# The RWKV-7 recurrence of a hybrid decoder layer: turned inverse factors by one 128x128 transposition per head pair, products split by chunk and by head parity, another order of the jobs

## The chip, the cores and the metric

The kernel runs on one core of a Trainium2 chip. The metric is the device time of one execution in microseconds; lower is better. The kernel is one launch that computes a whole decoder layer for 2048 tokens of width 1024 in float32.

## What is computed

The layer projects the tokens, runs differential attention over one half of the columns and an RWKV-7 time mixing over the other, projects back, and adds a mixture of experts and a gated per-layer embedding. The change touches the recurrence of the time mixing alone. There are 8 heads of 64 columns:

```python
def rwkv7_scan(r, w, k, v, a, b):
    def step(state, inp):
        r_t, w_t, k_t, v_t, a_t, b_t = inp
        sa = jnp.einsum('bhvk,bhk->bhv', state, a_t)
        state = (state * w_t[:, :, None, :] + sa[..., None] * b_t[:, :, None, :]
                 + v_t[..., None] * k_t[:, :, None, :])
        y = jnp.einsum('bhvk,bhk->bhv', state, r_t)
        return state, y
...
    r = zr + (token_shift(zr) - zr) * mu_rkv[0]      # k and v alike
...
    kk = k * k_k.reshape(H, N).astype(f32)
    kk = kk * lax.rsqrt(jnp.maximum(jnp.sum(kk * kk, axis=-1, keepdims=True), 1e-24))
    k = k * (1.0 + (a - 1.0) * k_a.reshape(H, N).astype(f32))
    y = rwkv7_scan(r, decay, k, v, -kk, kk * a)
    mu = jnp.mean(y, axis=-1, keepdims=True)
    var = jnp.mean(jnp.square(y - mu), axis=-1, keepdims=True)
    y = ((y - mu) * lax.rsqrt(var + GN_EPS)).reshape(B, S, H * N)
    y = y * gn_w.astype(f32) + gn_b.astype(f32)
    bonus = jnp.sum(r * k * r_k.astype(f32), axis=-1, keepdims=True) * v
    y = y + bonus.reshape(B, S, H * N)
    return (y * g).astype(h.dtype)
```

## The kernel before

Phases follow one another: projection, attention, the recurrence (`phase_rwkv`, about 1300 to 1985 us of the span), output projection, experts, the per-layer gate. The recurrence goes through 16 tiles of 128 tokens, each two chunks of 64. Within a chunk the token-by-token recurrence is solved with the inverse T of a 64x64 triangular matrix for each head, built up in levels: G3 gives the first level, and each of levels 1 to 5 turns T into its transpose (`Tr`), multiplies with the masked matrix (`X`, from `AR1`), multiplies the turned T with that (`TX`), and copies a part of the product into T by a mask (`fill_T`). Halves "a" and "b" are the even and the odd heads, and a chunk is one half of the 128 partitions. In `Tr`, `X` and `TX` of before each 64x64 product reads the partitions of its chunk and writes the same ones.

The loop is software-pipelined by hand. Step i of `steps` (line 1072) holds three parts for different tiles: "main", the inverse of tile i; "tail", what is left of the tile ahead of it (`W`, `MN`, `RT`, `Y0`, `S0`, `S1`, `Ya`, `Yb`, the normalization and output of y); and "prep", the inputs of tile i + 1 (`rkv`, `kk0`, `kp`, `kkn`, `b`, `Kh`, `Rh`, `T0` to `T3`). One pass of the loop is two steps. Nothing schedules at run time: each engine has its list (`PE_JOBS`, `ACT_EV`, `DVE_EV`, `POOL_EV`, lines 1006 to 1017), runs it strictly in this order, and counts one semaphore up for each entry; others wait for that count.

- TensorE runs the jobs; the main ones go round six banks of PSUM, so that a job waits until the one six ahead has been read out.
- ScalarE reads out `Tr`, `X`, `W`, `Y0`, `D` and `T0` to `T3` (`evac`, line 1258), and computes exponentials and squares. `sqk` is the square of `kk0`, `sqy` that of the centred y, `Pex` an exponential of what GpSimd writes in `ex` (c_cum in the rows).
- VectorE fills T (line 1360), masks G1 and G2 (line 1364), computes `kp` (lines 1381 and 1383), `ssk` (1386, 1388), reads out MN (1392, 1394), `kkn` (1396), RT (1399), S0 and S1 (1404, 1408), Y (1419), the mean (`s1`, `yc`, to line 1429), `Ah`, `Bh`, `s2` (1431 to 1433), `bon` and `yn` (1436, 1437).
- GpSimd runs, in each step: `rkv` (three operations over 1536 columns), `kk0`, `rsk` (waits for `ssk`), `ex`, `b` (waits for `kkn`), `Kh`, `Rh`, `rk`, `T_init`, `rsy` (waits for `s2`), three operations on `yo` (the first, line 1225, waits for `yn`), `bv`, `out`; then `rkv` of the next step.

In the rows, line 1528 is G3, 1534 G1 and G2, 1538 Tr, 1542 X, 1546 TX, 1550 W, 1555 to 1557 MN, 1561 RT, 1565 and 1567 Y0, 1571 S0 and S1, 1576 Y, 1579 D, 1584 T0 to T3, 1600 TX of level 5, 1602 Tr5, 1515 cum. A 64x64 product of float32 stands in the trace as two records, a 128x128 transposition as one.

Of the kernel before, what the change touches and what calls it, by code (L numbers as in the profile page):

```python
# [1019 lines left out]
CHUNKS = (slice(0, CK), slice(CK, 2 * CK))  # L1020


def phase_rwkv(nc, t, ident):
# [1618 lines left out]
```

## Time and profile before

| | |
|---|---|
| median of 3 runs | 3677.48 us (3675.54 to 3686.17) |
| the profiled execution, its own time | 3677.04 us |
| its span, first to last instruction | 3675.3 us |
| TensorE busy (matmul) | 3268.1 us, 89% |
| VectorE, ScalarE, GpSimd busy | 37%, 27%, 24% |
| the recurrence | about 1300 to 1985 us |

The busy shares are means over phases with different limits, so the recurrence has to be read by itself. In the rows below times are microseconds; in a timeline the bracket at the end is how long the engine stood idle ahead of the row, and what ended that. A group of matmuls shows the time from its first start to its last end, and "xN" the records in it.

### The profile page before, as it was taken

Reading aid. Unit: us, or ns where it says so; the run is one execution under the profiler, and the core shown is the slowest. Engines: PE = TensorE matmul, PEld = TensorE weight load, DVE = VectorE, ACT = ScalarE, POOL = GpSimd, SP = SyncE. Lnnn points to the kernel's source line nnn. Section 1 sums busy time; section 2 is a strip of 40 time slices with the busy share of each in tenths; the row PEclk is TensorE's granted clock in tenths of the full one; section 3 lists DMA queues with packets and bytes.
Section 4 is the critical chain, followed back from the end, with each engine's and each line's share of the span. In section 5 each row is a group of like instructions: output and inputs, shape, how many; then the busy total and the mean of one; then the engine's idle time right before and its main releaser. Section 6 shows DMA issues by size and latency. Waiting matters only on the chain. (4 is left out here: it accounts for less than half of the span.)

```text
span 3675.3 us, 70085 instructions
## 1 busy us (share of the span) xinstructions
PE 3268.1 (89%) x26336; PEld 2299.8 (63%) x26337; DVE 1364.8 (37%) x2425; ACT 978.2 (27%) x2040; POOL 864.1 (24%) x1064
## 2 busy tenths in 40 slices
PE   7999999988998578888885996799999999998799
PEld 5767878856666367777774885444444444444687
DVE  4334751036777444454443334311111111111565
ACT  3331210026777433333332111000000000000332
POOL 1001320002241467767662000000000000000343
PEclk9999999999999789999998997799999999999899
DMA  5444356360000212211112666246857665772443
GB/s 161 166 169 166 133 191 232 141 175 25 8 15 7 84 48 73 76 60 60 60 37 88 211 219 234 104 183 238 313 201 258 252 256 209 260 261 112 149 146 114
DMA packets 229220, 541.66 MB, mean 147 GB/s; under 512 B 26192, under 2 KB 62160, under 8 KB 220784
## 3 DMA queue, kind: packets, MB, share of 16 engines
q1 hardware_dynamic: 210656, 471.48, 36.5%
q0 software_dynamic: 11552, 41.95, 3.3%
q10 hardware_dynamic: 6768, 24.64, 1.6%
q8 instruction: 193, 3.16, 0.4%
q14 instruction: 51, 0.42, 0.0%
HBM read 408.52 MB, written 129.51 MB: 146 GB/s over the span
## 5 line engine op out<-in xcount | busy, mean ns | idle before, releaser
L559 PE MATMUL p_z<-w_in_part,hn_split 128*128 128x512 f32 x2304 | 537.5, 394 | 8.5 <-DVE w_in_part L388 4.5
L559 PEld LDWEIGHTS p_z<-w_in_part,hn_split 128*128 128x128 f32 x2304 | 434.3, 190 | 99.7 <-issue 4.8
L2311 PE MATMUL pe_gate<-w_gate_sb,e_xT 128*128 x752 | 336.4, 601 | 15.8 <-DMA w_down_sb<-in_w_down_dram 10.9
L2321 PE MATMUL pe_y<-w_down_sb,e_hT 128*128 x752 | 330.6, 592 | 1.2 <-DVE e_hT L2254 1.2
L2311 PE MATMUL pe_up<-w_up_sb,e_xT 128*128 x752 | 330.4, 592 | 0.0
L2271 DVE TENSOR_TENSOR e_h<-e_silu,pe_up 128x512 f32<-128x512 f32 x47 | 32.3, 687 | 622.9 <-issue 484.1
L2311 PEld LDWEIGHTS pe_up<-w_up_sb,e_xT 128*128 128x128 f32 x752 | 142.9, 190 | 179.9 <-issue 179.9
L2311 PEld LDWEIGHTS pe_gate<-w_gate_sb,e_xT 128*128 128x128 f32 x752 | 141.0, 193 | 178.5 <-issue 178.5
L2321 PEld LDWEIGHTS pe_y<-w_down_sb,e_hT 128*128 128x128 f32 x752 | 139.2, 190 | 158.8 <-issue 158.8
L2199 POOL COPY e_idx<-row_tokens 128x1 uint32 (+1 forms) x48 | 8.8, 183 | 973.0 <-PE pe_xT L2284 914.1
L1665 PE MATMUL pd_out<-d_w_out_part,d_mixT 128*128 128x512 f32 x768 | 187.8, 400 | 11.9 <-DVE d_w_out_part L1658 11.9
L919 PE MATMUL p_scores<-kT_all,qT_all 64*128 64x512 f32 (+3 forms) x768 | 177.5, 517 | 14.3 <-DVE ident_half L827 13.9
L776 ACT ACTIVATE prob<-p_scores,neg_max 128x640 f32<-128x640 f32 (+5 forms) x240 | 176.8, 744 | 19.2 <-DVE neg_max L848 12.8
L1665 PE MATMUL pf_gate<-f_w_gate,f_hgT 128*128 128x512 f32 x768 | 179.5, 393 | 2.4 <-DVE f_hgT L1658 2.4
L1665 PEld LDWEIGHTS pd_out<-d_w_out_part,d_mixT 128*128 128x128 f32 x768 | 143.4, 190 | 44.1 <-issue 12.3
L1665 PEld LDWEIGHTS pf_gate<-f_w_gate,f_hgT 128*128 128x128 f32 x768 | 146.0, 190 | 33.4 <-DVE f_hgT L1658 2.8
L961 PE MATMUL p_o<-v_all,attnT 128*128 128x128 f32 x1088 | 152.7, 281 | 7.8 <-issue 6.4
L961 PEld LDWEIGHTS p_o<-v_all,attnT 128*128 128x128 f32 x1088 | 138.0, 196 | 11.2 <-issue 10.8
L2260 DVE COPY e_y<-pe_y 128x512 f32<-128x512 f32 x47 | 32.5, 692 | 300.4 <-PE pe_y L2321 300.4
L1360 DVE COPY_PREDICATED c_T<-c_levels,p_ring 128x256 f32<-128x256 int32 x160 | 68.6, 444 | 178.6 <-PE p_ring L1546 91.5
L2225 ACT COPY e_xT<-pe_xT 128x512 f32<-128x512 f32 x48 | 28.1, 586 | 394.9 <-PE pe_xT L2284 394.9
L569 PE MATMUL p_l<-lora_in,hnT 128*128 128x288 f32 x512 | 130.1, 413 | 2.8 <-DVE lora_in L426 2.7
(412 smaller groups left out, 5544.3 us busy)
## 6 DMA issues: line engine op xcount, KB each, us to landing
w_gate_sb<-in_w_gate_dram SPq DMA_DIRECT2D x32, 2048.0 KB, 11.5
w_up_sb<-in_w_up_dram SPq DMA_DIRECT2D x32, 2048.0 KB, 16.4
w_down_sb<-in_w_down_dram SPq DMA_DIRECT2D x32, 2048.0 KB, 22.1
hn_split<-s_hT SPq DMA_DIRECT2D x48, 1024.0 KB, 5.1
s_y<-e_y ACTq DMA_DIRECT2D x47, 512.0 KB, 8.9
s_hT<-hn_split SPq DMA_DIRECT2D x16, 1024.0 KB, 6.5
s_y<-d_zeros SPq DMA_DIRECT2D x16, 1024.0 KB, 6.5
s_zr<-z_stage SPq DMA_DIRECT2D x48, 256.0 KB, 2.0
```

The source lines that it names most:

```text
L559: last = nc.tensor.matmul(bank, hs[m % 3][:, a, k, :].bitcast(F32R), w_part(c, b)[:, k, :].bitcast(F32R), start=(k == 0 and a == b == 0), ...
L569: last = nc.tensor.matmul(pL[:, 0:R_ALL], hT[i % 2][:, k, 1 - shifted:P + 1 - shifted], wl[:, k, shifted, :], start=(k == 0 and not shifte ...
L776: nc.scalar.activation(prob[g % 2][m][:, EDGE[g][c]:EDGE[g][c + 1]], scores_of(n, W[g][c])[:, m, :], ACT.Exp, bias=nmax[g % 2][:, c, m:m + ...
L919: return nc.tensor.matmul(out[:, m, a:b], qT[r, h, ROW[g], :], kT[r, h, k0:k0 + (b - a) // P, :], start=True, stop=stop)
L961: last = nc.tensor.matmul(pO[:], aT[n % 2][:, b * P:(b + 1) * P], v[:, HEAD[g], kb, :], start=(kb == 0), stop=(kb == ROW[g]))
L1360: return nc.vector.copy_predicated(T[s][:, half(f), :], m, src)
L1665: last = nc.tensor.matmul(out, lhsT(a, k), rhs(b, k), start=(start and k == 0 and n == 0), stop=(stop and k == steps - 1 and n == len(PART ...
L2225: nc.scalar.copy(xT[:, 0:4, :], p_xT[:, 0, :].rearrange("p (k n) -> p k n", k=4)).then_inc(xT_a, 1)
L2260: nc.vector.tensor_copy(y[s][:, BANK:D], p_y[:, 1, :]).then_inc(y_half[1], 1)
L2271: nc.vector.tensor_tensor(h[:], sg[:], p_u[:], ALU.mult).then_inc(h_done, 1)
L2311: last = nc.tensor.matmul(bank[:], xT[:, k, :], w[:, bass.ds(slot, 1), k, :].rearrange("p o n -> p (o n)"), start=(k == 0), stop=(k == KD ...
L2321: last = nc.tensor.matmul(p_y[:, half, :], hT[:, k, :], wd[:, bass.ds(slot, 1), k, half * BANK:(half + 1) * BANK].rearrange("p o n -> p (o ...
```

## The change

- `Tr` of levels 0 to 4: 16 products with an identity of 64, in two jobs, become one job of four 128x128 transpositions, one for each pair of heads; both halves of T must be filled before it. The result goes to a new buffer `TP`, whose partitions are the columns of a head (by its parity), read out by one copy of 512 columns in place of two of 256.
- `X` is split by chunk: `Xa` is the first chunk of all 8 heads. It reads the partitions of a chunk and writes those of a head's parity, and waits for both halves of T.
- `TX` keeps its halves by head parity; it reads the partitions of the parity and writes those of the chunk. It waits for both jobs of X. Level 5 has two jobs of 8 products too, in place of one of 16.
- The lists of TensorE, ScalarE and VectorE have a new order; the turn through the banks is counted from the lists by `before_in_bank`, since there are now 44 main jobs and not a multiple of six. GpSimd's list is as it was.

```diff
+PE_JOBS = ["cum", "G3a", "G3b", "G1a", "G1b",
+           "Tr0", "X1a", "X1b", "Wa", "TX1a", "TX1b", "Wb",
+           "Tr1", "X2a", "X2b", "G2a", "G2b", "TX2a", "TX2b", "MN0", "MN1",
...
-ACT_EV = ["P", "cumsb", "Tr0a", "Tr0b", "Wa", "X1a", "X1b", "Wb", "sqk", "Tr1a", "Tr1b", "Pex", "X2a", "X2b", "Y0", "Tr2a", "Tr2b",
+ACT_EV = ["P", "cumsb", "Tr0", "X1a", "X1b", "Wa", "sqk", "Wb", "Tr1", "X2a", "X2b", "Pex", "Tr2", "X3a", "X3b", "Y0",
...
+def before_in_bank(name):
+
+    k = PE_JOBS.index(name)
+    for back, names in ((0, PE_JOBS[:k]), (1, PE_JOBS[k:])):
+        same = [other for other in names if bank_of(other) == bank_of(name)]
+        if same:
+            return same[-1], back
...
-        TT = two("c_TT", [P, HV, CK]); X = sb("c_X", [P, HV, CK])
+        TT = two("c_TT", [P, HV, CK]); TP = sb("c_TP", [P, 4, 2, CK]); X = sb("c_X", [P, 2, 4, CK])
...
-                def tr(level, f):
-                    evac(f"Tr{level}{f}", TT[s][:, half(f), :], narrow)
+                def tr(level):
+                    evac(f"Tr{level}", TP[:].rearrange("p j c n -> p (j c n)"))
...
-                ev("TX5", lambda: nc.vector.copy_predicated(T[s][:], lv[:, 5, :].unsqueeze(1).broadcast_to([P, HV, CK]),
-                                                            bank("TX5").rearrange("p (h n) -> p h n", h=HV)), (PE, "TX5"))
...
-                def tr(level, f):
-                    chunked(f"Tr{level}{f}", hs_of(f), lambda b, h, r: nc.tensor.matmul(cols(b, h // 2, CK), T[s][r, h, :], i64[r, :], start=True, stop=True),
-                            (DV, ("G3" if level == 0 else f"TX{level}") + f, 0))
+                def tr(level):
+
+                    def make(b):
+                        for p in range(4):
+                            last = nc.tensor.transpose(b[:, p * P:(p + 1) * P], T[s][:, 2 * p:2 * p + 2, :].rearrange("p h n -> p (h n)"), ident[:])
+                        return last
+                    job(f"Tr{level}", make, (DV, "G3b" if level == 0 else f"TX{level}b", 0))
 
                 def x_(level, f):
-                    chunked(f"X{level}{f}", hs_of(f), lambda b, h, r: nc.tensor.matmul(cols(b, h // 2, CK), AR1[s][r, h, 0, :], T[s][r, h, :], start=True, stop=True),
-                            (DV, ("G1" if level == 1 else f"TX{level - 1}") + f, 0))
+                    r = CHUNKS[AB.index(f)]
+                    each(f"X{level}{f}", range(HV), lambda b, h: nc.tensor.matmul(cols(b[at(h)], h // 2, CK), AR1[s][r, h, 0, :], T[s][r, h, :], start=True, stop=True),
+                         (DV, "G1b" if level == 1 else f"TX{level - 1}b", 0))
 
                 def tx(level, f):
-                    chunked(f"TX{level}{f}", hs_of(f), lambda b, h, r: nc.tensor.matmul(cols(b, h // 2, CK), TT[s][r, h, :], X[r, h, :], start=True, stop=True),
-                            (AC, f"X{level}{f}", 0), (AC, f"Tr{level - 1}{f}", 0))
+                    def make(b):
+                        for h in hs_of(f):
+                            for c, r in enumerate(CHUNKS):
+                                last = nc.tensor.matmul(cols(b[r], h // 2, CK), TP[at(h), h // 2, c, :], X[at(h), c, h // 2, :], start=True, stop=True)
+                        return last
+                    job(f"TX{level}{f}", make, (AC, f"X{level}b", 0), (AC, f"Tr{level - 1}", 0))
...
-                x_(4, "a"); x_(4, "b"); tx(4, "a"); tx(4, "b")
-                tr(4, "a"); t_(0); tr(4, "b"); t_(1)
-                x_(5, "a"); t_(2); x_(5, "b"); t_(3); 
...
+                level(1); w_("a"); filled(1); w_("b")
+                level(2); g12("G2", 3); filled(2); two_jobs(("MN0", "MN1"), mn, (AC, "Wb", 0))
+                level(3); two_jobs(("RT0", "RT1"), rt); filled(3); each("Y0", range(HV), y0); s_(0)
+                level(4); s_(1); two_jobs(("Ya", "Yb"), y_, (DV, "RT1", 0), (DV, "S0", 0)); filled(4)
+                chunked("D", range(HV), d_, (DV, "G2b", 0), (AC, "vcopy", 1)); job("pc", chunk_ends)
+                level(5); t_(0); t_(1); filled(5); t_(2); t_(3)
```

How this moves instructions, at three places. First TensorE, in a step of the loop, from TX of level 1 (before) and from `Wb` (after) to the first product of `MN`. Before:

```order
L1546 MATMUL p_ring<-c_X,c_TT 64x64 x8
L1464 REGISTER_ALU
L1546 MATMUL p_ring<-c_X,c_TT 64x64 x8
L1534 MATMUL p_ring<-c_cT 64x128 x16
L1464 REGISTER_ALU
L1538 MATMUL p_ring<-c_i,c_T 64x64 x8
L1464 REGISTER_ALU x2
L1538 MATMUL p_ring<-c_i,c_T 64x64 x8
L1555 MATMUL p_ring<-c_Bh,c_WU 64x64
L1556 MATMUL p_ring<-c_WU,c_Bh 64x64
```

and in the changed kernel, where L1563 is W, L1545 the transposition, L1551 X, L1538 G2, L1558 TX and L1568 MN:

```order
L1563 MATMUL p_ring<-c_AD,c_TT 64x128 x8
L1468 REGISTER_ALU x2
L1545 MATMUL p_ring<-ident,c_T 128x128 x4
L1551 MATMUL p_ring<-c_T,c_AR 64x64 x8
L1468 REGISTER_ALU
L1551 MATMUL p_ring<-c_T,c_AR 64x64 x8
L1538 MATMUL p_ring<-c_cT 64x128 x16
L1468 REGISTER_ALU
L1558 MATMUL p_ring<-c_X,c_TP 64x64 x16
L1568 MATMUL p_ring<-c_Bh,c_WU 64x64
```

What moved: `Tr1`, `X2`, `G2` and `TX2` now all stand ahead of `MN`; before, `X2` and `TX2` stood behind it.

Second ScalarE, the same stretch: `Wb` (before) or `Wa` (after), and what follows. Before:

```order
L1258 COPY c_WU<-p_ring 128x4x128
L1248 ISA
L1287 ACTIVATE c_sq<-c_kk 128x512
L1248 REGISTER_ALU
L1258 COPY c_TT<-p_ring 128x4x64
L1248 REGISTER_ALU
L1258 COPY c_TT<-p_ring 128x4x64
L1248 REGISTER_ALU
L1290 ACTIVATE c_Pex<-c_cum 128x512
```

After:

```order
L1272 COPY c_WU<-p_ring 128x4x128
L1262 ISA
L1299 ACTIVATE c_sq<-c_kk 128x512
L1262 REGISTER_ALU
L1272 COPY c_WU<-p_ring 128x4x128
L1262 REGISTER_ALU
L1272 COPY c_TP<-p_ring 128x512
L1262 REGISTER_ALU
L1272 COPY c_X<-p_ring 128x256
L1262 REGISTER_ALU
```

What moved: `sqk` (c_sq from c_kk, which waits for GpSimd's `kk0`) stood behind the copies of both halves of W; now it stands between them. `Pex`, which was ahead of the copies of X2, is now behind them.

Third VectorE, from the two halves of Y on. Before:

```order
L1419 TENSOR_TENSOR c_y<-p_ring,c_Y 128x4x64
L1346 REGISTER_ALU
L1419 TENSOR_TENSOR c_y<-p_ring,c_Y 128x4x64
L1424 TENSOR_REDUCE c_s<-c_y 128x8
L1426 TENSOR_SCALAR c_s<-c_s 128x8
L1429 TENSOR_TENSOR c_y<-c_y,c_s 128x512
```

After:

```order
L1426 TENSOR_TENSOR c_y<-p_ring,c_Y 128x4x64
L1353 REGISTER_ALU
L1426 TENSOR_TENSOR c_y<-p_ring,c_Y 128x4x64
L1353 REGISTER_ALU
L1367 COPY_PREDICATED c_T<-c_levels,p_ring 128x4x64
L1353 REGISTER_ALU
L1367 COPY_PREDICATED c_T<-c_levels,p_ring 128x4x64
L1433 TENSOR_REDUCE c_s<-c_y 128x8
L1435 TENSOR_SCALAR c_s<-c_s 128x8
```

What moved: the two fills of level 4 now stand ahead of the mean of y; before, they stood behind `s2`. The two fills of level 5 took their place.

## Rows read from the trace of the kernel before

**Rows 1.** The page, first part: engine, busy us, share of the span, instructions.

```profile
PE 3268.1 (89%) x26336; PEld 2299.8 (63%) x26337; DVE 1364.8 (37%) x2425; ACT 978.2 (27%) x2040; POOL 864.1 (24%) x1064
```

**Rows 2.** GpSimd in order of time: start us, length us, operation, count, idle before.

```profile
1602.15 1.27 POOL L1177 TENSOR_TENSOR c_kk<-c_rkv,c_kk 128x512 f32<-128x512 f32 x1 [0.16 <-issue]
1609.46 1.65 POOL L1177 TENSOR_TENSOR c_rsk<-c_ssk,c_consts 128x8 f32<-128x8 f32 x1 [6.04 <-DVE c_ssk L1388]
...
1629.36 1.27 POOL L1225 TENSOR_TENSOR c_yo<-c_y,c_gnw 128x512 f32<-128x512 f32 x1 [1.12 <-DVE c_y L1437]
...
1646.68 1.26 POOL L1177 TENSOR_TENSOR c_kk<-c_rkv,c_kk 128x512 f32<-128x512 f32 x1 [0.16 <-issue]
...
1669.62 1.28 POOL L1225 TENSOR_TENSOR c_yo<-c_y,c_gnw 128x512 f32<-128x512 f32 x1 [1.05 <-DVE c_y L1437]
...
1686.91 1.27 POOL L1177 TENSOR_TENSOR c_kk<-c_rkv,c_kk 128x512 f32<-128x512 f32 x1 [0.16 <-issue]
```

**Rows 3.** The same view: the first and the fourteenth start of line 1225.

```profile
1373.86 1.27 POOL L1225 TENSOR_TENSOR c_yo<-c_y,c_gnw 128x512 f32<-128x512 f32 x1 [0.97 <-DVE c_y L1437]
...
1929.39 1.27 POOL L1225 TENSOR_TENSOR c_yo<-c_y,c_gnw 128x512 f32<-128x512 f32 x1 [2.23 <-DVE c_y L1437]
```

**Rows 4.** Waits of ScalarE from 1300 to 1985 us: total us, times, longest.

```profile
ACT c_Pex L1290 <- POOL c_cum L1177: 68.9, 15, 5.2
...
ACT c_sq L1287 <- POOL c_kk L1177: 32.1, 8, 5.4
```

**Rows 5.** ScalarE in order of time, one step, columns as in rows 2.

```profile
1647.97 0.63 ACT L1287 ACTIVATE c_sq<-c_kk 128x512 f32<-128x512 f32 x1 [3.51 <-POOL c_kk L1177]
...
1653.81 0.63 ACT L1258 COPY c_X<-p_ring 128x256 f32<-128x256 f32 x2
```

**Rows 6.** TensorE in order of time, the same step.

```profile
1647.93 0.28 PE L1555 MATMUL p_ring<-c_Bh,c_WU 64*64 64x64 f32 x2
...
1654.40 1.15 PE L1546 MATMUL p_ring<-c_X,c_TT 64*64 64x64 f32 x32 [1.87 <-ACT c_X L1258]
...
1657.22 0.66 PE L1571 MATMUL p_ring<-c_S,c_MT 64*64 64x64 f32 x16
...
1659.55 0.66 PE L1571 MATMUL p_ring<-c_S,c_MT 64*64 64x64 f32 x16
...
1668.58 0.33 PE L1584 MATMUL p_ring<-ident,c_AD 128*128 128x128 f32 x1
...
1669.16 0.68 PE L1538 MATMUL p_ring<-c_i,c_T 64*64 64x64 f32 x16
```

**Rows 7.** VectorE in order of time, the same step.

```profile
1650.11 0.17 DVE L1388 TENSOR_SCALAR c_ssk<-c_ssk 128x8 f32<-128x8 f32 x1
1650.87 0.42 DVE L1392 TENSOR_TENSOR c_MT<-p_ring,c_i 128x256 f32<-128x256 f32 x1 [0.59 <-PE p_ring L1557]
...
1653.71 0.74 DVE L1399 TENSOR_TENSOR c_RpT<-p_ring,c_cT 128x256 f32<-128x256 f32 x2
...
1660.25 0.42 DVE L1404 TENSOR_TENSOR c_Stmp<-p_ring,c_NN 128x256 f32<-128x256 f32 x1 [1.15 <-PE p_ring L1571]
...
1661.76 0.75 DVE L1419 TENSOR_TENSOR c_y<-p_ring,c_Y 128x256 f32<-128x256 f32 x2
...
1665.47 0.69 DVE L1433 TENSOR_REDUCE c_s<-c_sq 128x8 f32<-128x512 f32 x1
```

**Rows 8.** TensorE in order of time: first jobs of the same step.

```profile
1636.77 0.80 PE L1528 MATMUL p_ring<-c_cT 64*64 64x64 f32 x26
...
1641.94 0.97 PE L1542 MATMUL p_ring<-c_T,c_AR 64*64 64x64 f32 x26 [1.40 <-issue]
```

**Rows 9.** TensorE in order of time: from one pass of the loop to the next.

```profile
1679.76 2.05 PE L1515 MATMUL p_ring<-c_sig,c_maskG 128*128 128x512 f32 x2 [3.61 <-issue]
1681.73 1.29 PE L1528 MATMUL p_ring<-c_cT 64*64 64x64 f32 x26
```

**Rows 10.** Stretch, its us, TensorE busy (records), granted clock, DMA share, GB/s.

```profile
1679.70:1684.90 5.20, 5.14 (x71) 0.50 1.02 377
```

More of the change, by code:

```diff
@@ L1012 @@
 PREP = PREP_JOBS + ("P", "cumsb", "Pex", "sqk", "vcopy", "kp", "ssk", "kkn", "Ah", "Bh", "bon", "T_init", "rkv", "kk0", "rsk", "ex", "b", "Kh", "Rh", "rk", "bv")
-ACT_EV = ["P", "cumsb", "Tr0a", "Tr0b", "Wa", "X1a", "X1b", "Wb", "sqk", "Tr1a", "Tr1b", "Pex", "X2a", "X2b", "Y0", "Tr2a", "Tr2b",
-          "X3a", "X3b", "Tr3a", "Tr3b", "D", "sqy", "pc", "X4a", "X4b", "vcopy", "Tr4a", "T0", "Tr4b", "T1", "X5a", "T2", "X5b", "T3", "Tr5"]
-DVE_EV = ["G3a", "G3b", "G1a", "G1b", "TX1a", "TX1b", "G2a", "G2b", "kp", "ssk", "MN0", "MN1", "kkn", "RT0", "RT1", "TX2a", "TX2b", "S0",
-          "S1", "TX3a", "TX3b", "Ya", "Yb", "s1", "yc", "Ah", "Bh", "s2", "TX4a", "TX4b", "bon", "yn", "TX5"]
+ACT_EV = ["P", "cumsb", "Tr0", "X1a", "X1b", "Wa", "sqk", "Wb", "Tr1", "X2a", "X2b", "Pex", "Tr2", "X3a", "X3b", "Y0",
+          "Tr3", "X4a", "X4b", "D", "sqy", "pc", "vcopy", "Tr4", "X5a", "X5b", "T0", "T1", "T2", "T3", "Tr5"]
+DVE_EV = ["G3a", "G3b", "G1a", "G1b", "TX1a", "TX1b", "kp", "ssk", "G2a", "G2b", "TX2a", "TX2b", "MN0", "MN1", "kkn", "RT0", "RT1", "TX3a", "TX3b",
+          "S0", "S1", "Ya", "Yb", "TX4a", "TX4b", "s1", "yc", "Ah", "Bh", "s2", "TX5a", "TX5b", "bon", "yn"]
 POOL_EV = ["rkv", "kk0", "rsk", "ex", "b", "Kh", "Rh", "rk", "T_init", "rsy", "bv", "out"]
@@ L1272, in x_ @@
                 def x_(level, f):
-                    evac(f"X{level}{f}", X[:, half(f), :], narrow)
+                    evac(f"X{level}{f}", X[:, AB.index(f), :, :], narrow)
                 if "prep" in what:
@@ L1388, in step @@
                 ev("ssk", lambda: nc.vector.tensor_scalar(ssk[:], ssk[:], 1e-24, None, ALU.max))
+                for f in AB:
+                    masked(f"G2{f}", AR2, f)
+                for f in AB:
+                    fill_T(f"TX2{f}", 2, f)
                 for c in range(2):
@@ L1420, in step @@
                                                                 heads(Y0[:])[:, half(f), :], ALU.add), (PE, f"Y{f}"), (AC, "Y0"))
+                for f in AB:
+                    fill_T(f"TX4{f}", 4, f)
                 dve.drain()
@@ L1454, in ready @@
                     for name in names:
-                        ring, size = (MAIN_JOBS, BANKS) if name in MAIN_JOBS else (PREP_JOBS, 2)
-                        k = ring.index(name)
-                        e, other = owner(ring[k - size])
-                        if k >= size or not first:
-                            asked.append((e, other, 0 if k >= size else 1))
+                        last, back = before_in_bank(name)
+                        if not (back and first):
+                            asked.append((*owner(last), back))
                     for e in (AC, DV, PO):
@@ L1589, in step, with level, filled @@
                 g12("G1", 2)
[L1590 to L1602 removed]
+                def level(l):
+                    tr(l - 1); x_(l, "a"); x_(l, "b")
+                def filled(l):
+                    tx(l, "a"); tx(l, "b")
+                level(1); w_("a"); filled(1); w_("b")
[4 more added lines that the diff above has]
+                level(5); t_(0); t_(1); filled(5); t_(2); t_(3)
+                chunked("Tr5", range(HV), lambda b, h, r: nc.tensor.matmul(cols(b, h, CK), T[s][r, h, :], i64[r, :], start=True, stop=True), (DV, "TX5b", 0))
             steps(pe, step)
```

61 lines of the change are left out of this document (20 added, 41 removed), and 6 rows, old and new, of the table PE_JOBS.

## The prediction

> **What bounds the kernel now.** The page says that TensorE is busy 89% of the span [rows 1], but that is a mean over six phases; the change touches only the recurrence, some 685 us. There I read the engines one after the other in order of time, GpSimd first, because it is the one with a serial chain. From the start of its first operation on `yo` (line 1225) to the start of `kk0` of the next step it takes 17.3 us in both steps shown (1629.36 to 1646.68, 1669.62 to 1686.91) [rows 2]; it is the same sequence of operations every time and waits for nobody in it. From `kk0` on it waits for others: `yo` can begin only when VectorE has `yn`. That half, L, is 27.2 us in the step that begins a pass of the loop (1602.15 to 1629.36) and 22.9 us in the other (1646.68 to 1669.62). So one turn is 17.3 + L: 44.5 and 40.3 us. Thirteen turns take 555.5 us, 42.7 each [rows 3], which makes the mean L 25.4. **What the change does to the time is what it does to L**, as long as GpSimd has no pause between `yo` and `kk0`.
>
> L differs for a reason. ScalarE's `sqk` needs `kk0`, and it waited for it in 8 steps of 15 (32.1 us) [rows 4]. In these TensorE is early. In the others TensorE comes late: the clock and a stall at the start of a pass [rows 9, 10] hold it up, and `rsk` waited 6.04 us for `ssk` [rows 2], which stands behind the masks of G2 on VectorE.
>
> **Part 1, what TensorE saves.** A turning of both halves is 32 records; such a group takes 0.93 us from first to last start (1.15 less 0.22), 30 ns a record [rows 6]. Four transpositions take 0.58 us to the next 64x64 record (1668.58 to 1669.16) [rows 6], and I add 0.12 for the change of shape ahead of them: 0.7. Five levels save 5 x 0.25 = 1.2 us a step. `T0` to `T3` stand in two groups and not four, about 0.5 us less. X and TX now keep to one half of the partitions within a job and go to the other in the next. G3 is written like that already: 26 records in 0.80 us, 23 ns each, against 30 [rows 8, 6]. That is up to 0.2 us in each of ten pairs, 2 us. Together up to 4 us of a step, at least 1.7. It ends the time only where TensorE is the late one.
>
> The Trainium skill (TensorE: Matmul & The Clock Gate, Part 3, The mechanism) says that a weight load overlaps running matmuls only when its row group differs, which speaks against X by chunk and TX by parity. By that rule the pair would cost more than the 0.93 us of before, and L would be up to 1 us longer. The rows of G3, with one row group in each job, do not agree with it at this size.
>
> **Part 2, where the waits go.** `sqk` now stands ahead of the copy of `Wb`, and `X2` and `TX2` ahead of `MN`. I walk L in a step where TensorE is early, with 0 at the end of `kk0` (1647.94 in the rows), 0.2 us from an engine's end to the next one's start.
> - ScalarE: `sqk` to 0.6 (next start 0.54 after its own); `Wb`, `Tr1` (512 columns, 0.5 each), `X2a`, `X2b` (two in 0.63) end at 2.2 [rows 5]. TX2 starts at 2.4. Before it started at 6.46 (1654.40), behind `Pex`, but `MN` had started at 0.0 (1647.93) [rows 6]. `Pex` waited 68.9 us in all [rows 4]; that wait goes, since X2 is read out before it.
> - TensorE: TX2 0.75, then `MN`, 2.9 us until VectorE's first read (1647.93 to 1650.87) [rows 6, 7]: read begins at 6.2. VectorE is free by then: `kp` and `ssk` to 2.3 (1650.28), G2's masks 1.3, TX2's fills 0.8.
> - TensorE goes on from 6.0: Tr2 0.7, X3 0.8, RT 0.5, wait for X3's copies to 8.4, TX3 0.8, Y0 and S0 2.3 (1655.33 to 1657.66) [rows 6]: 11.5. VectorE's reads of MN and RT take 3.6 (1650.87 to 1654.45) [rows 7], to 9.8, and TX3's fills to 10.6: both hidden by Y0.
> - S0 read out and S1 sent: 13.15 (Tr3 and X4 fill it). S1's start to its state 1.6 (1659.55 to 1661.17) [rows 6, 7]: 14.8. Two halves of Y 0.75: 15.5. Here the fills of level 4 have been put in, 0.8 us: 16.3.
> - Mean, centring, `Ah`, `Bh`, `s2`: 3.65 (1662.51 to 1666.16) [rows 7], 19.9. From there to `yo` 3.46 (1666.16 to 1669.62) [rows 7, 2]: 23.4. The fills of level 5 and `bon` stand ahead of `yn` now; X5's copies wait behind `sqy`, so TX5 runs at 20.8 to 21.5, fills and `bon` end at 23.0 and `yn` at 23.6: `yo` at 23.7.
>
> With `kk0` itself (1.27) L is **25.0 us**, 2.1 more than in the early step of before and 2.2 less than in the late one. A turn would be 42.3 us at full clock.
>
> **Part 3, the clock.** TensorE is now early in every step. It has `Tr5` done at 23.6, G3 starts 1.1 later, and from there to the end of G2 are 9 us of jobs (with about 1 us of waiting for G1's masks ahead of X1): it stands before TX2 at about 34, and TX2 may start at 17.3 + 25.0 + 2.4 = 44.7. Stalls of 1.4 us marked "issue" [rows 8] take up to 3 us of that; at the start of a pass the 3.61 us stall and the low clock [rows 9] take 6. What is left is 4 to 8 us of standing still. After 3.61 us of it this trace shows a granted clock of 0.50, 1.2 GHz, for 5.2 us [rows 9, 10]; 26 records of G3 take 1.29 us there and not 0.80 [rows 9, 8], 1.7 times the spacing. If some 4 us of TX2 and MN run so, 4 x (1 - 1/1.7) = 1.6 us are lost, on the path that sets L; I take 1.5. For "issue" stalls that fall into L, 0 to 1.4 us, I take 0.5. L = 25.0 + 1.5 + 0.5 = 27.0, and a turn is 44.3.
>
> **The sum.** 13 turns x (44.3 - 42.7) = +21 us. In the last two steps nothing is prepared, `sqk` does not wait, and TensorE's savings count: -3 to -4 us. That gives +17. The profiled execution took 3677.0 (span 3675.3 and 1.7 around it), 0.4 under the median of the runs. Forecast: 3677 + 17 = **3694 us**, 0.46% slower. The bounds: L without the clock's cost and without stalls, 25.0, gives 13 x (42.3 - 42.7) - 4 = -9 us, 3668; both in full, with X and TX at 30 ns (0.6 in L) and stalls of 1.4, give L 28.6 and +38, 3715.
>
> **The rivals.**
> - *Warm*: TensorE stands still but the clock stays, or comes back before MN. For it: the waits of 1.87 us ahead of TX2 [rows 6] left the clock high. Against it: 4 us and more is longer than the 3.61 that did not. L 25.0 to 25.5: 3668 to 3675, no change or barely faster. 0.25.
> - *Faster*: the chain through `kk0` does not decide, TensorE's jobs do, so that the loss of `Pex`'s wait (2 us), 4 us of jobs and part of the 1.03 us ahead of `Tr5` all count: 5 us x 15 = -75, 3602. Against it stands the code: `Wb`, X2 and so TX2 cannot be read out before `sqk`, and GpSimd has no idle time to give. Half-way, with an L of 24 (copies or fills hidden that I count), it is 3655. Together 0.13.
> - *Slower by more*: the row-group rule holds for X and TX and the "issue" stalls fall into L in full; L over 28.6, from 3715 up, 3725 in the middle. It decides from where TX2 and X3 take over 1.5 us each. 0.10.
> - *The transposition is not the cheap one*: if `Tr` came out as two records at full length each, 1.2 us a level, TensorE's savings are gone; but only Tr2 and Tr3 lie in L, +1 us, +13: 3707. The rows of line 1584 with the same call [rows 6] speak against it. It is in the forecast's share.
>
> **How the numbers follow.** Forecast 0.52, warm 0.25, faster 0.13, slower by more 0.10. About 0.3%, 11 us, is what a measurement of this kernel can tell from no change. Slower by over that: most of the forecast's share and the last rival, 0.57. Within: the warm one and the forecast's low edge, 0.29. Faster: 0.14. The range leaves out the far end of the faster rival and of the slower one: 3655 to 3722.
>
> **What the profile after would show.** The idle time ahead of `sqk` on ScalarE in nearly every step and not in 8 of 15; long and short turns of GpSimd both near 44 us, with 17.3 of it unchanged; TensorE's longest wait ahead of TX of level 2, several us each, and a low granted clock behind it; `Pex` no longer waited for; four records of 128x128 in `Tr`. TensorE busy less in the recurrence. I am wrong if GpSimd pauses between `yo` and `kk0`, if L comes out under 24.5 us, or if TensorE isn't idle ahead of TX2.

## The result, and the profile after

| | before | after |
|---|---|---|
| median | 3678.44 us (4 runs, 3675.54 to 3686.17) | 3717.45 us (4 runs, 3713.62 to 3719.07) |
| ratio of after to before | | 1.0101, 95% interval 1.0083 to 1.0119 |
| the profiled execution, its span | 3677.04, 3675.3 | 3719.07, 3717.3 |
| mean of 13 turns | 42.73 us | 46.70 us |

The change makes the kernel 39 us slower. The forecast was +17 us, 3694: the right sign, the right stage, and less than half of the size.

TensorE, first part of the page after, answers to [rows 1]: 34 us less work, and a longer run.

```profile
PE 3234.5 (87%) x24096; PEld 2258.9 (61%) x24097; DVE 1357.2 (37%) x2441; ACT 957.4 (26%) x1960; POOL 863.5 (23%) x1064
```

GpSimd in order of time, as in [rows 2, 3] (start us, length us, ..., idle before): the first operation on `yo` of the first and the fourteenth turn, and two turns in the middle. In the kernel after it is line 1239, and its `kk0` is line 1191.

```profile
1370.11 1.27 POOL L1239 TENSOR_TENSOR c_yo<-c_y,c_gnw 128x512 f32<-128x512 f32 x1 [2.74 <-DVE c_y L1446]
...
1621.76 1.26 POOL L1191 TENSOR_TENSOR c_kk<-c_rkv,c_kk 128x512 f32<-128x512 f32 x1 [0.16 <-issue]
...
1646.49 0.20 POOL L1229 TENSOR_TENSOR c_tiny<-c_s,c_consts 128x8 f32<-128x8 f32 x1 [6.35 <-DVE c_s L1442]
...
1650.14 1.26 POOL L1239 TENSOR_TENSOR c_yo<-c_y,c_gnw 128x512 f32<-128x512 f32 x1 [1.32 <-DVE c_y L1446]
...
1667.39 1.26 POOL L1191 TENSOR_TENSOR c_kk<-c_rkv,c_kk 128x512 f32<-128x512 f32 x1 [0.16 <-issue]
...
1692.98 1.64 POOL L1191 TENSOR_TENSOR c_rsy<-c_tiny,c_consts 128x8 f32<-128x8 f32 x1
1698.29 1.26 POOL L1239 TENSOR_TENSOR c_yo<-c_y,c_gnw 128x512 f32<-128x512 f32 x1 [3.68 <-DVE c_y L1446]
...
1977.21 1.26 POOL L1239 TENSOR_TENSOR c_yo<-c_y,c_gnw 128x512 f32<-128x512 f32 x1 [3.62 <-DVE c_y L1446]
```

From 1370.11 to 1977.21 are 13 turns of 46.70 us. From `yo` to `kk0` it is 17.25 us (1650.14 to 1667.39), as before. So all of the growth is in L, which is 28.4 us in the first of the two turns shown and 30.9 in the second, 29.4 in the mean of 13; 27.0 was forecast. The two kinds of turn alternate. Thirteen turns grew by 51.6 us together. The first `yo` starts 3.8 us earlier than in [rows 3], and the two turns behind these thirteen, in which nothing is prepared, take 60.3 us and not 64.6. Together that is 43.5 us, where the two profiled executions differ by 42.0; the other 1.5 us lie outside these turns.

Waits of ScalarE and TensorE from 1300 to 2025 us (total us, times, longest), against [rows 4]:

```profile
ACT c_sq L1299 <- POOL c_kk L1191: 132.1, 15, 11.7
...
ACT c_Pex L1304 <- POOL c_cum L1191: 48.5, 15, 3.4
```

```profile
PE p_ring L1558 <- ACT c_X L1272: 110.1, 30, 10.4
```

`sqk` waits for `kk0` in all 15 turns, where before it waited in 8; behind it stand the copies of `Wb`, `Tr1` and `X2`, and behind these `TX2` on TensorE, its longest wait. The first job after that wait, in the two turns, and what clock it gets (stretch, its us, busy us of each engine, granted clock, DMA share, GB/s):

```profile
1625.54 1.29 PE L1558 MATMUL p_ring<-c_X,c_TP 64*64 64x64 f32 x26 [5.39 <-ACT c_X L1272]
...
1670.97 1.29 PE L1558 MATMUL p_ring<-c_X,c_TP 64*64 64x64 f32 x26 [8.93 <-ACT c_X L1272]
```

```profile
1340.00:1930.00 590.00, 429.55 (x10355) 382.03 (x10350) 254.98 (x527) 191.49 (x409) 367.51 (x254) 0.84 0.16 56
1625.50:1631.00 5.50, 5.46 (x129) 5.39 (x128) 2.15 (x5) 0.63 (x1) 2.88 (x2) 0.57 0.01 3
1663.00:1675.00 12.00, 4.03 (x99) 4.07 (x101) 4.27 (x8) 2.77 (x6) 8.23 (x5) 0.57 0.22 84
1689.20:1695.00 5.80, 5.80 (x54) 5.23 (x52) 2.84 (x6) 3.42 (x8) 2.04 (x3) 0.50 0.01 3
```

26 records of TX take 1.29 us, the time that G3 took at the low clock in [rows 9]. A little later, at the high clock, X3 and TX3 take 0.80 us, as G3 does in [rows 8]. VectorE's first read of MN stands ahead of them:

```profile
1630.93 0.42 DVE L1401 TENSOR_TENSOR c_MT<-p_ring,c_i 128x256 f32<-128x256 f32 x1 [3.18 <-PE p_ring L1570]
```

```profile
1631.58 0.80 PE L1551 MATMUL p_ring<-c_T,c_AR 64*64 64x64 f32 x26
...
1633.22 0.80 PE L1558 MATMUL p_ring<-c_X,c_TP 64*64 64x64 f32 x26 [0.19 <-ACT c_X L1272]
```

So far everything is close to the forecast. What was not forecast stands at the end of the turn. VectorE in the long one:

```profile
1685.36 0.74 DVE L1426 TENSOR_TENSOR c_y<-p_ring,c_Y 128x256 f32<-128x256 f32 x2
1686.02 0.42 DVE L1367 COPY_PREDICATED c_T<-c_levels,p_ring 128x256 f32<-128x256 int32 x1
1688.16 0.44 DVE L1367 COPY_PREDICATED c_T<-c_levels,p_ring 128x256 f32<-128x256 int32 x1 [1.71 <-PE p_ring L1558]
1688.69 0.69 DVE L1433 TENSOR_REDUCE c_s<-c_y 128x8 f32<-128x512 f32 x1
...
1691.53 0.68 DVE L1442 TENSOR_REDUCE c_s<-c_sq 128x8 f32<-128x512 f32 x1
1696.18 0.78 DVE L1367 COPY_PREDICATED c_T<-c_levels,p_ring 128x256 f32<-128x256 int32 x2 [3.98 <-PE p_ring L1558]
1696.85 0.68 DVE L1445 TENSOR_REDUCE c_bon<-c_rkp 128x8 f32<-128x512 f32 x1
1697.45 0.68 DVE L1446 TENSOR_TENSOR c_y<-c_y,c_rsy 128x512 f32<-128x512 f32 x1
```

and TensorE: `T0` and TX of level 5 in the shorter turn, the job that the fill at 1688.16 waits for, and `T0` and TX of level 5 in the longer turn, where this stretch runs at the low clock:

```profile
1646.06 0.30 PE L1597 MATMUL p_ring<-ident,c_AD 128*128 128x128 f32 x1 [1.04 <-DVE c_Bh L1441]
...
1647.12 0.98 PE L1558 MATMUL p_ring<-c_X,c_TP 64*64 64x64 f32 x32
...
1687.44 0.45 PE L1558 MATMUL p_ring<-c_X,c_TP 64*64 64x64 f32 x9 [2.17 <-issue]
...
1693.67 0.47 PE L1597 MATMUL p_ring<-ident,c_AD 128*128 128x128 f32 x1
...
1695.34 0.98 PE L1558 MATMUL p_ring<-c_X,c_TP 64*64 64x64 f32 x32
```

Two pairs of fills hold the path from `kk0` to `yo` in this turn. The second fill of level 4 (1688.16) stands ahead of the mean (1688.69), and `y` had been there since 1686.1. The fills of level 5 (1696.18) stand ahead of `bon` and `yn` (1697.45), though `rsy`, the only thing that `yn` needs, had been there since 1694.6 (1692.98 + 1.64).

### The profile page after: what moved, and what is told of

Same layout as the page of the kernel before. It is cut to its first block and busy times, and to the rows that moved or that the text cites. A ratio compares the mean times of both kernels' runs of the same rounds, so it can differ in the third digit from the quotient of the medians.

```text
span 3717.3 us, 65274 instructions
## 1 busy us (share of the span) xinstructions
PE 3234.5 (87%) x24096; PEld 2258.9 (61%) x24097; DVE 1357.2 (37%) x2441; ACT 957.4 (26%) x1960; POOL 863.5 (23%) x1064
## 5 line engine op out<-in xcount | busy, mean ns | idle before, releaser
L2324 PE MATMUL pe_gate<-w_gate_sb,e_xT 128*128 x752 | 336.7, 601 | 14.5 <-DMA w_down_sb<-in_w_down_dram 9.6
L1558 PE MATMUL p_ring<-c_X,c_TP 64*64 64x64 f32 x2560 | 96.5, 253 | 127.1 <-ACT c_X L1272 110.1
L1558 PEld LDWEIGHTS p_ring<-c_X,c_TP 64*64 64x64 f32 x2560 | 86.4, 161 | 136.7 <-issue 136.4
L1367 DVE COPY_PREDICATED c_T<-c_levels,p_ring 128x256 f32<-128x256 int32 x192 | 79.0, 442 | 174.1 <-PE p_ring L1558 110.5
```

Of the source, the lines that this page charges most:

```text
L1367: return nc.vector.copy_predicated(T[s][:, half(f), :], m, src)
L1558: last = nc.tensor.matmul(cols(b[r], h // 2, CK), TP[at(h), h // 2, c, :], X[at(h), c, h // 2, :], start=True, stop=True)
L2324: last = nc.tensor.matmul(bank[:], xT[:, k, :], w[:, bass.ds(slot, 1), k, :].rearrange("p o n -> p (o n)"), start=(k == 0), stop=(k == KD ...
```

## The experiments

Mean turn is the time from the first to the fourteenth start of GpSimd's first operation on `yo`, over 13, in the profiled execution. Clock is the granted clock of the stretch from 1340 to 1930 us. Each ratio is against the kernel before as it was measured beside that run; its median was 3678.4 to 3680.4 us.

| run | median us | ratio to before | mean turn | clock |
|---|---|---|---|---|
| before | 3678.44 | | 42.73 | 0.94 |
| after | 3717.45 | 1.0101 | 46.70 | 0.84 |
| order_only | 3714.08 | 1.0093 (1.0067 to 1.0119) | 46.60 | 0.89 |
| forms_only | 3721.29 | 1.0112 (1.0085 to 1.0139) | 45.73 | 0.80 |
| before_joint | 3713.04 | 1.0083 (1.0057 to 1.0109) | 44.86 | 0.94 |
| after_no_mul | 3723.40 | 1.0117 (1.0089 to 1.0145) | 43.27 | 0.87 |
| late_sqk | 3660.66 | 0.9941 (0.9924 to 0.9959) | 42.61 | 0.88 |
| after_yn | 3699.44 | 1.0049 (1.0032 to 1.0065) | 44.85 | 0.86 |
| after_yn_tx4 | 3683.67 | 1.0007 (0.9994 to 1.0020) | 43.95 | 0.86 |
| late_yn | 3646.77 | 0.9898 (0.9880 to 0.9916) | 41.43 | 0.88 |
| late_yn_tx4 | 3653.38 | 0.9922 (0.9900 to 0.9945) | 41.57 | 0.89 |
| order_late | 3650.51 | 0.9917 (0.9889 to 0.9946) | 41.55 | 0.96 |
| before_late | 3689.39 | 1.0024 (1.0007 to 1.0040) | 43.40 | 0.94 |
| forms_filler | 3733.08 | 1.0138 (1.0113 to 1.0162) | 46.10 | 0.87 |
| after_filler | 3722.62 | 1.0109 (1.0090 to 1.0129) | 45.68 | 0.94 |
| after_filler_dosed | 3712.35 | 1.0087 (1.0069 to 1.0105) | 45.92 | 0.93 |

### Is GpSimd's chain with L the turn?

after_no_mul leaves one multiplication out of the chain between `yo` and `kk0`, so it computes something else; it serves to measure the chain alone:

```diff
-                    pool.tensor_tensor(rkv[n][:], rkv[n][:], mu[:], ALU.mult)
-                    pool.drain()
```

> The changed kernel without one of GpSimd's operations in the chain between yo and kk0: the multiplication of the shifted r, k and v by mu is left out (so the token shift is computed without its coefficient). Its three instructions take about 1.2 us each, 3.6 us in a chunk. Theory A (GpSimd's chain and the path behind kk0 together are the turn, L does not depend on it): each of the 13 turns and the shorter ones shorten by 3.6 us, 46 to 54 us in all, so 3663 to 3672 us. Rival B (TensorE's stream sets the turn): 3710 to 3720 us.

By the time it looks like a refutation: 3723 us, rival B's side. The trace says otherwise. `yo` to `kk0` is 13.7 us in place of 17.25, and the mean turn is 3.43 us shorter. The total hides it, because other numbers come out of the recurrence and more blocks of tokens go through the experts. GpSimd in this run, and then the group of `pe_gate`, a product of the experts, on the page of this run and of the kernel after:

```profile
1573.53 1.26 POOL L1237 TENSOR_TENSOR c_yo<-c_y,c_gnw 128x512 f32<-128x512 f32 x1 [4.65 <-DVE c_y L1444]
...
1587.23 1.27 POOL L1191 TENSOR_TENSOR c_kk<-c_rkv,c_kk 128x512 f32<-128x512 f32 x1 [0.16 <-issue]
```

```profile
L2322 PE MATMUL pe_gate<-w_gate_sb,e_xT 128*128 x800 | 360.8, 605 | 14.4 <-DMA w_down_sb<-in_w_down_dram 9.5
```

```profile
L2324 PE MATMUL pe_gate<-w_gate_sb,e_xT 128*128 x752 | 336.7, 601 | 14.5 <-DMA w_down_sb<-in_w_down_dram 9.6
```

50 blocks of tokens and not 47 (16 records each); a block takes 7.2 us in this group (336.7 us over 47) and as much in each of its two other products, so three more are some 64 us. Theory A holds for the turn: in this kernel it is GpSimd's chain plus L.

### The order, and what hangs behind `kk0`

order_only has the three lists of the change (`PE_JOBS`, `ACT_EV`, `DVE_EV`) over the old forms.

> The kernel before with the new order of jobs alone (level by level, Wa and Wb behind the products of level 1, G2 behind X2, the fills of level 4 ahead of the mean), on TensorE, ScalarE and VectorE, with the old forms of the transpositions, X and T X. Theory A (the order costs the time): 3710 to 3740 us, turns of 46 to 48 us, ScalarE's wait of c_sq for c_kk over 100 us. Rival B (the forms cost it): 3670 to 3685 us.

3714 us, turns of 46.60, ScalarE's wait for `kk0` 110 us from 1370 to 1915: theory A. The order alone costs what the whole change costs.

late_sqk takes kk0's users off TensorE's way. On ScalarE:

```diff
                 w_("a")
-                ev("sqk", ...)
                 w_("b")
                 tr(1)
                 x_(2, "a")
                 x_(2, "b")
-                ev("Pex", ...)
+                ev("sqk", ...)
                 tr(2)
                 x_(3, "a")
                 x_(3, "b")
+                ev("Pex", ...)
```

and on VectorE `kp` and `ssk` behind the fills of level 2.

> The changed kernel with three operations moved, nothing else: on ScalarE the squares of kk0 (sqk, which wait for GpSimd) stand behind the evacuations of X2 instead of between the two of W, and Pex behind those of X3; on VectorE the products of k (kp) and the sum of squares (ssk), which wait for the same kk0, stand behind the fills of level 2 instead of ahead of the masks of G2. So TensorE's jobs Wb to TX2 wait no more for GpSimd. Theory A (each turn is 17.3 us of GpSimd from yo to the end of kk0 plus L, and L grew because the new order hangs levels 1b and 2 of the inverse behind kk0): TX2 is done when kk0 comes, L falls from 29.4 us to about 21 to 23, the turn from 46.7 to 38 to 40, the time to 3600 to 3635 us, and ScalarE's wait of c_sq for c_kk falls from 132 us to under 40. Rival B (the matmuls' new forms and the lower clock cost the time, not what stands behind kk0): 3700 to 3720 us.

57 us below the kernel after and 0.6% below the one before. The direction is A's, the size is not: L came down to 25.3 in the mean and not to 21 to 23, the turn to 42.6, and ScalarE still waits 82 us for `kk0` and not under 40, now where less stands behind it. In every second turn `yn` stood behind the fills of level 5 again, and TensorE had a new idle time of 3 to 4 us marked "issue" in place of the wait.

### The two pairs of fills

after_yn, on VectorE of the changed kernel:

```diff
-                for f in AB:
-                    fill_T(f"TX5{f}", 5, f)
                 ev("bon", ...)
                 ev("yn", ...)
+                for f in AB:
+                    fill_T(f"TX5{f}", 5, f)
```

> The changed kernel with bon and yn ahead of the fills of level 5 on VectorE, as the kernel before had them, and nothing else moved. Theory A (L is what the walk from kk0 to yo gives, and in the long turns yn stood 2 us behind its root because of these fills): the 7 long turns of 13 shorten by about 2 us, in all 13 us, so 3700 to 3708 us. Rival B (TensorE's stream sets the turn here too, and the later fills of level 5 take back what yo gains): 3714 to 3722 us.

after_yn_tx4 also moves the two `fill_T(f"TX4{f}", 4, f)` from ahead of the mean to behind `s2`.

> As after_yn, and the fills of level 4 stand behind the sum s2 on VectorE instead of ahead of the mean, as the kernel before had them; TensorE's new order and the new forms stay. Theory A (the mean and all behind it were held by the fill of TX4b, 2.4 us in the long turns, about 0.9 us in the others): with yn's gain 26 to 32 us in all, 3685 to 3692 us. Rival B (level 5 now starts some 4 us later on TensorE, and it is TensorE's stream that sets the turn): 3714 to 3725 us.

3699.4 and 3683.7: 18.0 and 33.8 us of the 39, what A said and 0.6 and 1.3 us more. In the trace GpSimd's wait ahead of `yo` falls from 32.7 us (longest 3.7) to 11.2 us (longest 1.0) from 1370 to 1915. The kernel after, then after_yn_tx4:

```profile
POOL c_yo L1239 <- DVE c_y L1446: 32.7, 12, 3.7
```

```profile
POOL c_yo L1239 <- DVE c_y L1444: 11.2, 12, 1.0
```

### The best version, and what bounds it

late_yn is late_sqk with after_yn's move; late_yn_tx4 has both pairs of fills late; order_late is late_yn with the old forms.

> The run late_sqk (3661 us) with the sum for the bonus and the scaling of y (bon, yn) ahead of the two fills of level 5 on VectorE instead of behind them. In every second turn of late_sqk yn stood 3 to 4 us behind the reciprocal root that it waits for, because of these fills. Theory A (with the users of kk0 out of the way TensorE's own stream, its work and its stalls for instructions, is the turn of 42.6 us): yo starts earlier in these turns, but the mean turn stays within 0.5 us, 3655 to 3668 us. Rival B (GpSimd's chain and L are the turn): every second turn is 3 us shorter, 3635 to 3645 us.

> The run late_yn (3647 us) with the fills of level 4 behind s2 on VectorE, as the kernel before had them: the users of kk0 late, both pairs of fills behind the mean's work. Theory A (with kk0's users out of the way TensorE's own stream is close to the bound, and the later level 5 costs as much as the earlier mean gives): 3642 to 3655 us. Rival B (the path from kk0 to yo is still the longer one, and the 16 us that the same move gave after after_yn come again): 3628 to 3638 us.

> The run order_only (old forms in the new order, 3714 us) with the moves of late_sqk and late_yn: the squares of kk0 behind X2 and Pex behind X3 on ScalarE, kp and ssk behind the fills of level 2 and yn ahead of the fill of level 5 on VectorE. Theory A (what hangs behind kk0 was the cost of the order, as with the new forms, and the old forms let a half of a level start early, worth the 33 us that before_joint lost): 3610 to 3640 us, below late_yn. Rival B (TensorE's stream with its 140 further instructions a chunk is the turn): 3645 to 3670 us.

late_yn gives 14 us over late_sqk, close to rival B's 16 to 26 and more than A's nothing: the mean turn fell by 1.2 us, where A allowed 0.5. late_yn_tx4 gives nothing further, as A said. GpSimd and TensorE in late_yn (first and fourteenth turn; TensorE's longest waits from 1370 to 1915 us):

```profile
1364.46 1.27 POOL L1239 TENSOR_TENSOR c_yo<-c_y,c_gnw 128x512 f32<-128x512 f32 x1 [0.97 <-DVE c_y L1444]
...
1903.07 1.27 POOL L1239 TENSOR_TENSOR c_yo<-c_y,c_gnw 128x512 f32<-128x512 f32 x1 [0.89 <-DVE c_y L1444]
```

```profile
PE p_ring L1569 <- issue: 22.8, 7, 3.6
PE p_ring L1519 <- issue: 20.1, 6, 3.7
PE p_ring L1558 <- issue: 14.9, 9, 2.2
PE p_ring L1551 <- DVE c_AR L1371: 11.1, 14, 0.9
```

No wait for `kk0` is left among them. What bounds it now looks like TensorE's own stream with its "issue" stalls, 5.2 us a turn against 3.5 in the kernel after; that late_yn_tx4 gives nothing agrees, but no run took these stalls away. late_yn is 1.0% faster than the kernel before and 1.9% faster than the one after. order_late is level with it: rival B, and the 33 us that A hoped for from the old forms did not come. So in the new order the forms neither cost nor give anything that shows.

before_late tries the same on the old order:

> The kernel before with only the users of kk0 moved back: the squares behind X2 and Pex behind the turned factors of level 2 on ScalarE, kp and ssk behind the fills of level 2 and kkn behind S0's state on VectorE. Theory A (kk0 holds TensorE in the kernel before too, 32 us of ScalarE's wait and 25 us of TensorE's on it): 3655 to 3668 us. Rival B (these waits were cover for other stalls, and kkn and what GpSimd makes of it come too late for Ah, Bh and rsy): 3678 to 3695 us.

3689.4, 0.24% slower than before (interval 0.07 to 0.40%): rival B, with a mean turn 0.7 us longer. Which of its two reasons decides was not separated.

### The forms in the old order

> The kernel before with the new forms alone: the turned factors by one 128x128 transposition per head pair and one evacuation per level, X by chunk, T X by head parity, the last product in two halves; the jobs of TensorE and the evacuations stand in the order of the kernel before. Theory A (the order costs the time, the forms do not): 3650 to 3680 us, 0 to 25 us below the kernel before, since each level has one evacuation fewer. Rival B (the forms cost: products that stay on one half of the rows follow each other more slowly, or a level waits for both its halves): 3695 to 3720 us.

> The kernel before with its old forms, its old order and the same instructions; only the waits of the inverse's jobs are made joint, as the new forms need them: the turned factors and X of either half of the heads wait for the fills of both halves of the level before, and T X of either half waits for the evacuations of both halves of X and of the turned factor. Theory A (the new forms cost +41 us in the old order because no half of a level can start before the other is done, so TensorE waits at each level, and then runs at the low clock more often): 3700 to 3725 us, turns of 44.5 to 46 us, TensorE's idle time before its jobs that VectorE or ScalarE ends up by 1.5 to 3 us a turn, over 150 us at the low clock. Rival B (the forms cost by the products themselves, the 128x128 transpositions or the placing of the stalls for instructions): 3675 to 3690 us.

forms_only is 41 us slower: rival B, against my expectation. before_joint changes the waits alone, no instruction that computes:

```diff
-  (DV, ("G3" if level == 0 else f"TX{level}") + f, 0)
+  (DV, ("G3" if level == 0 else f"TX{level}") + "b", 0)
-  (AC, f"X{level}{f}", 0), (AC, f"Tr{level - 1}{f}", 0)
+  (AC, f"X{level}b", 0), (AC, f"Tr{level - 1}b", 0)
```

It costs 33 us, most of these 41. From the start of G3's second fill to the end of the last fill of level 5, in VectorE's timeline and in the mean of 13 tiles, the inverse takes 36.6 us before, 39.2 in before_joint and 39.1 in forms_only: 2.6 and 2.5 us more. That is what a half of the heads gains by starting a level while the other half is being filled. Half of theory A fell: in before_joint the clock is as high as before (0.94) and the cost is there all the same. The other 8 us of forms_only hold its low clock (0.80) and whatever the forms themselves give or take; no run separates the two.

### The clock

after_filler puts seven products that nobody reads ahead of level 2's TX, where TensorE waits for `kk0`; after_filler_dosed five or nine, by the turn. forms_filler puts one ahead of the TX of levels 1 to 3 in forms_only.

```diff
+                def filler(n_):
+                    if "main" in what:
+                        pe.wait_ge(AC.sem, AC.value("cumsb", i))
+                        for _ in range(n_):
+                            nc.tensor.matmul(ps[:, BANKS, :], maskG[:, 1, :], sig[n][:], start=True, stop=True)
...
-                level(2); g12("G2", 3); filled(2)
+                level(2); g12("G2", 3); filler(7); filled(2)
```

> The changed kernel with seven products of 128x512 per chunk, whose result nobody reads, ahead of level 2's T X, where TensorE stands idle for 5.7 or 9.2 us for GpSimd's kk0. Theory A (the low clock of T X 2 and MN comes from that idle time and costs 1.6 us a turn, as the prediction sized it, and perhaps as much again where the clock falls a second time): 3680 to 3697 us. Rival B (the low clock costs nothing on the path, or the filler delays what it stands ahead of by as much as it gives): 3712 to 3725 us.

> The run after_filler with the filler cut to the idle time: five products in the chunk whose TensorE stood idle for 5.7 us ahead of T X 2 in the changed kernel, nine in the one that stood idle for 9.2 us, at the 0.82 us each that after_filler showed. In after_filler seven of them made L 3.7 us shorter in the turns with the long wait and 1.5 us longer in the others. Theory A (the low clock after the idle time costs 1.5 us and more a turn, and after_filler lost that gain to fillers that were too long in one chunk and too few in the other): 3680 to 3700 us. Rival B (the gain in the long turns came from elsewhere, or is given back on TensorE before the next kk0): 3710 to 3725 us.

> The run forms_only (new forms in the old order, 3721 us) with three more products per chunk, 128x512 each, whose result nobody reads, in the gaps of TensorE between X and T X of levels 1, 2 and 3. They do no needed work and can only fill gaps. Theory A (a good part of the loss is the low clock that TensorE is given after it has stood idle, 235 us of the stage against 68 us before): the time at the low clock falls below 150 us and the run takes 3690 to 3712 us. Rival B (the low clock is a by-product and the waits are the cost): 3721 to 3740 us, since each filler adds up to 0.9 us where its gap is shorter.

The fillers do lift the clock, from 0.84 to 0.94 and 0.93 in the kernel after, and the mean turn of these two profiled executions falls by 1.0 and 0.8 us. The times give +5 and -5 us to the kernel after, both ratios inside its interval (1.0083 to 1.0119), and +12 us to forms_only in forms_filler. That does not mean that the low clock is free. In the kernel after it is 5.3 us in the mean of 14 turns (4.8 to 5.6, at a granted clock of 0.54 to 0.68) from the first product of TX2 to the first read of MN. In after_filler_dosed it is 3.57 us, 1.7 less, in five of the seven turns with nine fillers, as in the first of the two turns below. But in six of the seven turns with five fillers TX2 starts 5.5 to 5.9 us behind the end of `kk0` and not 2.5, about 3 us later. It waits for nobody there: a new stall stands ahead of the rest of G2 (line 1538), and the fillers (line 1605) run behind that. GpSimd's `kk0`, VectorE's read of MN, and TensorE:

```profile
1574.55 1.27 POOL L1191 TENSOR_TENSOR c_kk<-c_rkv,c_kk 128x512 f32<-128x512 f32 x1 [0.16 <-issue]
...
1618.86 1.27 POOL L1191 TENSOR_TENSOR c_kk<-c_rkv,c_kk 128x512 f32<-128x512 f32 x1 [0.16 <-issue]
```

```profile
1581.71 0.43 DVE L1401 TENSOR_TENSOR c_MT<-p_ring,c_i 128x256 f32<-128x256 f32 x1 [1.65 <-PE p_ring L1570]
```

```profile
1578.14 0.80 PE L1558 MATMUL p_ring<-c_X,c_TP 64*64 64x64 f32 x26 [1.39 <-ACT c_X L1272]
...
1618.97 0.73 PE L1538 MATMUL p_ring<-c_cT 64*64 64x128 f32 x17 [2.57 <-issue]
1619.63 6.18 PE L1605 MATMUL p_ring<-c_sig,c_maskG 128*128 128x512 f32 x10
1625.74 0.80 PE L1558 MATMUL p_ring<-c_X,c_TP 64*64 64x64 f32 x26
```

TensorE's stalls from 1370 to 1915 us of after_filler_dosed, that one first; the kernel after has none ahead of G2:

```profile
PE p_ring L1538 <- issue: 16.9, 6, 2.9
...
PE p_ring L1568 <- issue: 6.3, 10, 1.0
```

Rival B stands for all three, in the kernel after by its second reason: the filler delays what it stands ahead of by as much as it gives. Whether a filler that leaves room for that stall could save more stays open.

## Why the prediction was right and wrong, point by point

- **The stage and the bound.** Right. `yo` to `kk0` stayed at 17.25 us, and after_no_mul shows that L does not absorb a shorter chain (the turn fell by 3.43 us of 3.55).
- **Where the wait goes.** Right: `sqk` in 15 of 15 turns, TX2 at 2.5 us behind the end of `kk0` (1623.02 to 1625.54), 2.4 forecast. MN is read at 7.9 (1630.93); the walk had 6.2 and 1.6 for the clock. `Pex` still waits (48.5 us), against the text; it costs nothing, because `Tr2` behind it waits for MN.
- **The forms.** The saving of at least 1.7 us in a step where TensorE is the late one was wrong where it could show, in the old order. Records and busy time went down, but the inverse ended 2.5 us later, since a level's halves wait for each other. The prediction had counted instructions and not their waits. X by chunk, 26 records in 0.80 us, is as fast as G3 in [rows 8], and so is TX by parity: the row-group rival is out.
- **The clock.** The fall came, with the spacing as sized, and its price on TX2 and MN was right: 1.7 us a turn by after_filler_dosed, 1.5 forecast. A second fall at 1689 us was not foreseen.
- **The fills of level 4 and 5, the step that failed.** It is the last two bullets of the walk of L. The table has the mean of the 13 turns, counted from the end of `kk0`; the forecast is the walk with its 2.0 us for the clock and for stalls.

| | forecast | measured |
|---|---|---|
| both halves of Y read out | 17.5 | 18.0 |
| the mean begins, behind the fills of level 4 | 18.3 | 19.6 |
| `s2` ends | 21.9 | 23.1 |
| `yo` begins, behind the fills of level 5 | 25.7 | 28.2 |

So the fills of level 4 hold the mean for 1.6 us and not 0.8, and `s2` to `yo` takes 5.1 us and not 3.8: 2.1 us of the 2.4 that L is over the forecast. It is the long turns that do it: there the mean stands 2.3 us behind Y and `yn` begins 2.7 us behind `rsy`, in the short ones both are 0.8. "0.8 us" for level 4 took only the fills' length: where TX4b comes late, by a stall of 2.17 us, they take the mean with them. For level 5 the walk had TX5 at 20.8 to 21.5, 23.5 at most with the 2.0 us. It ran at 24.1 us (1647.12) in the shorter turn and at 26.7 (1695.34) in the longer. `T0` and `T1` stand ahead of TX5 in TensorE's list, and in the shorter turn they wait for `Bh`, which VectorE makes behind the mean; the walk checked ScalarE's list ahead of X5 and not TensorE's ahead of TX5. In the longer turn most of what stands from `D` to `T1` runs at the low clock: from the start of `D` to TX5 it is 7.6 us there, and 4.7 in the shorter one without its wait. By an estimate from these two, TX5 would have run 2.9 us earlier at the high clock, and its fills would have been done before `rsy`. The runs agree: after_yn takes 1.85 us off the mean turn, where the walk had 0.3 for these fills, and after_yn_tx4 a further 0.90.
- **What is left of L.** 0.5 us up to Y: S0's state took 1.0 us in the mean and 0.43 at best, and a stall of 0.6 to 1.1 us stood in Y0 in about every second turn.
- **The stalls.** 0.5 us was allowed for "issue" stalls in L; they are 1.5 us a turn there, 1.0 of it ahead of TX4b. So one of the two conditions of the rival "slower by more" came true, and L (29.4, over 28.6) and the time (3717, over 3715) are where it had them. Its other condition, the row-group rule, did not. That the upper bound of 3715 came so near is in part luck: it had 0.6 us for X and TX that did not occur, and nothing for the fills.
- **The tail.** -3 to -4 us forecast, -4.3 measured, and 3.8 at the start that were not counted.
- **The signs of being wrong.** None of the three came: all of them looked for an L too small or another bound, and none for an L too large. The turns were not both near 44 us but 44.3 to 46.3 and 47.8 to 48.1 in alternation.

## What to carry to other kernels

When an operation is moved ahead of others on an in-order engine, its price is the latest moment at which its input can come, less the moment at which the engine is free for what stands behind it: walk the input's own chain through the list of the engine that makes it. Put on a serial path only what the path needs: moving two pairs of fills behind the mean and `yn` took back 34 us of 39, moving the users of `kk0` back took 57. These do not add up as shares of one sum, since each move lets the next wait decide. And merging two half-wide operations saves instructions but joins their waits: before_joint lost 33 us with the same instructions.
